# Causal mask from one shared row and an on-chip triangle, and the last two experts weighed one at a time, in an eight-core decoder block with a product-key expert layer

## The edit

The mask input is gone. Its row for a core (which keys are hidden from all 32 own tokens) is appended to the tensor of norm weights, 256 numbers on each of 4 partitions. TensorE spreads this row over the scores with a one-row matmul against ones, and two matmuls of 32 columns add a triangle for the own keys, which VectorE makes near the start out of the distance tile. At the end, the last two gathers (`LATE = 2`) are each weighed alone: dot, gelu, weigh and the wait of TensorE go by one expert, not by two; `share_of` counts the weighings.

```diff
--- before.py
+++ after.py
@@ -52,12 +52,18 @@
     return sum(low_by_pool(m) == by_pool for m in range(SPLIT0, n + 1))
 
 
+def share_of(g):
+
+    late = GATHERS - LATE
+    return g // GROUP if g < late else late // GROUP + g - late
+
+
 def home(g):
 
     return (UNITS // 2 + g) % HOMES
 
 
-def block_kernel(nc, all_T, stream, keys, hidden, gains, experts, out):
+def block_kernel(nc, all_T, stream, keys, gains, experts, out):
     f32, f32r, u32, i32 = mybir.dt.float32, mybir.dt.float32r, mybir.dt.uint32, mybir.dt.int32
     ALU, ACT, AX = mybir.AluOpType, mybir.ActivationFunctionType, mybir.AxisListType
     ctx = ExitStack()
@@ -94,8 +100,9 @@
         iota = sb("iota", [P, TOPK], i32)
         ident = sb("ident", [P, P])[:, :]
         same = sb("same", [P, P])[:, :]
-        mask = sb("mask", [OWN, 2, T])
-        gains_sb = sb("gains_sb", [GROUPS, P + 2 * QUARTER])
+        tri = sb("tri", [OWN, OWN])
+        gains_sb = sb("gains_sb", [GROUPS, P + 2 * QUARTER + T])
+        hidden = gains_sb[0:1, P + 2 * QUARTER:P + 2 * QUARTER + T]
         ones = sb("ones", [P, P])
         stats = sb("stats", [P, 64])
...
@@ -285,7 +292,6 @@
                     load_pair(n)
                 if n == V0:
                     sp.dma_start(gains_sb[:, :], gains).then_inc(gains_loaded, 16)
-                    sp.dma_start(mask[:, :, :], hidden.rearrange("p (b t) -> p b t", t=T)).then_inc(mask_loaded, 16)
                 if n in (CONV0, UNITS - 4):
 
                     sp.wait_ge(x_summed, 1)
@@ -427,10 +433,10 @@
                 act.activation(gates[:, r, :], best[:, r, :], ACT.Exp, bias=neg_peak[:, r:r + 1],
                                accum_out=gate_sum[:, r:r + 1]).then_inc(gates_ready, 1)
 
-            def gelu_group(g):
-
-                act.wait_ge(dot_ready, g + GROUP)
-                act.activation(gelu[:, g:g + GROUP], dots[:, g:g + GROUP], ACT.Gelu, scale=ffn_rstd
+            def gelu_group(g, size=GROUP):
+
+                act.wait_ge(dot_ready, g + size)
+                act.activation(gelu[:, g:g + size], dots[:, g:g + size], ACT.Gelu, scale=ffn_rstd
                                ).then_inc(gelu_ready, 1)
 
             score_round(0)
@@ -444,8 +450,10 @@
             score_round(1)
             gate_round(1)
             act.preload_act_table(ACT.Gelu)
-            for g in range(AHEAD, GATHERS, GROUP):
+            for g in range(AHEAD, GATHERS - LATE, GROUP):
                 gelu_group(g)
+            for g in range(GATHERS - LATE, GATHERS):
+                gelu_group(g, 1)
             act.preload_act_table(ACT.Sqrt)
             act.wait_ge(up_used, GATHERS)
             act.activation(end_squares[:, :], end_ps, ACT.Square, accum_out=end_square).then_inc(end_squared, 1)
@@ -469,6 +477,7 @@
             dve.tensor_scalar(ident, distance[:, :], float(P), None, ALU.is_equal).then_inc(consts_ready, 1)
             link(dve.tensor_scalar(distance_in_group[:, :], distance[:, :], OWN - 1, None, ALU.bitwise_and))
             dve.tensor_scalar(same, distance_in_group[:, :], 0.0, None, ALU.is_equal).then_inc(consts_ready, 1)
+            dve.tensor_scalar(tri[:, :], distance[0:OWN, 0:OWN], float(P), NEG, ALU.is_gt, ALU.mult).then_inc(tri_ready, 1)
 
             dve.wait_ge(x_loaded, 16)
             for k in range(0, KC, 2):
@@ -633,19 +642,19 @@
                 dve.scalar_tensor_tensor(down_of(g), down_of(g), 1.0, x_wide[:, :, :].rearrange("p c n -> p (c n)"),
                                          ALU.mult, ALU.mult, accum_out=dots[:, g:g + 1]).then_inc(dot_ready, 1)
 
-            def weigh(g):
-
-                part = slice(g, g + GROUP)
-                dve.wait_ge(gelu_ready, g // GROUP + 1)
+            def weigh(g, size):
+
+                part = slice(g, g + size)
+                dve.wait_ge(gelu_ready, share_of(g) + 1)
                 dve.tensor_tensor(shares[:, part, :], shares[:, part, :],
-                                  gelu[:, part].unsqueeze(2).to_broadcast([P, GROUP, OWN]),
+                                  gelu[:, part].unsqueeze(2).to_broadcast([P, size, OWN]),
                                   ALU.mult).then_inc(spread_ready, 1)
 
-            def dot_group(g):
-
-                for i in range(GROUP):
+            def dot_group(g, size=GROUP):
+
+                for i in range(size):
                     dot(g + i)
-                weigh(g)
+                weigh(g, size)
 
             choose(0)
             share(0)
@@ -658,8 +667,10 @@
             dve.tensor_scalar(late_rows[:, 0, :], late, 2.0, None, ALU.mult)
             dve.tensor_scalar(late_rows[:, 1, :], late, 2.0, 1.0, ALU.mult, ALU.add).then_inc(late_ready, 1)
             share(1)
-            for g in range(AHEAD, GATHERS, GROUP):
+            for g in range(AHEAD, GATHERS - LATE, GROUP):
                 dot_group(g)
+            for g in range(GATHERS - LATE, GATHERS):
+                dot_group(g, 1)
 
             dve.wait_ge(end_squared, 1)
             link(dve.tensor_tensor(result[:, :], end_ps, gain_final[:, :], ALU.mult))
@@ -771,10 +782,11 @@
                     done.then_inc(qb_turned, 1)
                 if n == CH0 + 1:
 
-                    pe.wait_ge(mask_loaded, 16)
-
                     pe.wait_ge(k_ready, 2)
-                    pe.matmul(att_ps, same[0:OWN, :], mask[:, :, :], start=True, stop=False)
+                    pe.matmul(att_ps, ones[0:1, :], hidden.unsqueeze(1).to_broadcast([1, 2, T]), start=True, stop=False)
+                    pe.wait_ge(tri_ready, 1)
+                    for b in range(2):
+                        pe.matmul(att_ps[:, b, HALO:HALO + OWN], same[0:OWN, :], tri[:, :], start=False, stop=False)
                     pe.wait_ge(q_ready, 1)
                     for h in range(HEADS):
                         rows, at = slice(HD * (h % 2), HD * (h % 2) + HD), h % 4 * OWN
@@ -851,8 +863,7 @@
 
             def sum_up(g):
 
-                if g % GROUP == 0:
-                    pe.wait_ge(spread_ready, g // GROUP + 1)
+                pe.wait_ge(spread_ready, share_of(g) + 1)
                 wait_up(pe, g)
                 quarters(spread[:, g // TOPK, g % TOPK, :], up_of(g), end_ps, False, g == GATHERS - 1
                          ).then_inc(up_used, 1)
...
@@ -937,11 +948,11 @@
         others = [t for t in range(T) if t not in own and t not in halo][:T - HALO - OWN]
         order = np.concatenate([halo, own, others])
         rows = np.where(order[:, None] >= 0, x[order], np.zeros((1, 1), x.dtype))
-        hidden = (order[None, :] > own[:, None]) | (order[None, :] < 0)
-        mask = np.tile(np.where(hidden, NEG, 0.0).astype(np.float32), (1, 2))
+        hidden = np.where((order > own[-1]) | (order < 0), NEG, 0.0).astype(np.float32)
         in_maps.append({
-            "all_T": feature_major(rows), "hidden": mask, **shared})
-    names = ["all_T", "stream", "keys", "hidden", "gains", "experts"]
+            "all_T": feature_major(rows), "gains": np.concatenate([gains, np.tile(hidden, (GROUPS, 1))], axis=1),
+            **shared})
+    names = ["all_T", "stream", "keys", "gains", "experts"]
     nc = bacc.Bacc("TRN2", target_bir_lowering=False, num_devices=CORES)
     args = [nc.dram_tensor(f"in_{k}", in_maps[0][k].shape, mybir.dt.from_np(in_maps[0][k].dtype),
                            kind="ExternalInput").ap() for k in names]
...
```

More of the change, by code:

```diff
@@ L196, in block_kernel @@
         keys_loaded = [sem(f"keys_loaded{r}") for r in range(ROUNDS)]
[L197 to L200, removed]
+        x_loaded, gains_loaded, own_turned, own_ready, out_stored = map(
+            sem, ("x_loaded", "gains_loaded", "own_turned", "own_ready", "out_stored"))
+        unit_used, memsets_done, iota_ready, consts_ready, tri_ready = map(
+            sem, ("unit_used", "memsets_done", "iota_ready", "consts_ready", "tri_ready"))
         gains_spread, gains_ready = map(sem, ("gains_spread", "gains_ready"))
@@ L928 @@
     shared = {
-        "stream": stream, "keys": keys, "gains": gains,
+        "stream": stream, "keys": keys,
         "experts": np.concatenate([np.asarray(peer_down)[0], np.asarray(peer_up)[0]], axis=1),
```

## The program it belongs to

```python
h = rmsnorm(x, norm_mix_g)
b_gate, c_gate, h_c, q, k, v = split(h @ w_in)
# conv group: y = b_gate * causal_dwconv3(c_gate * h_c)
# attention group: 8 heads of 64; a key after the query gets NEG before the softmax
s_own = einsum("hqd,hjd->hqj", q, k) * scale
s_own = where(k_pos <= q_pos, s_own, NEG)
x = x + concat(rmsnorm(y_conv), rmsnorm(y_attn)) @ w_out
# experts: per token and head the 16 best of 128 x 128 product keys
hn = rmsnorm(x, norm_ffn_g)
eidx, g = top16(hn @ w_query, keys), softmax(top scores)   # 8 heads
act = gelu(einsum("chkd,cd->chk", expert_down[eidx], hn))  # exact gelu
x = x + einsum("chk,chkd->cd", g * act, expert_up[eidx])
out = rmsnorm(x, final_norm_g)
```

## The kernel as it stood

| | before |
|---|---|
| median of 3 executions | 194.85 us (194.7 to 194.87) |
| profiled execution | 194.94 us |
| span of the slowest core (core 3) | 193.1 us |
| spans of the eight cores | 190.8 to 193.1 us |
| busy: TensorE / VectorE / ScalarE / GpSimd | 101.8 / 86.1 / 39.2 / 49.5 us |
| moved by DMA | 61.17 MB, mean 317 GB/s |
| chain that ended last | DMA 64%, TensorE 25%, issue 4%, VectorE 3%, GpSimd 1%, ScalarE 1% |

### One profiled run, no edit

How to read it: one execution, slowest core, us unless ns; L and a number is a source line. 1 busy time by engine, 2 the same in 40 slices (tenths; PEclk the granted TensorE clock), 3 DMA queues, 4 the chain that set the end, 5 groups by cost and what they waited for, 6 DMA issues and landing times.

```text
span 193.1 us, 2111 instructions; the slowest of 8 cores (190.8 to 193.1 us)
## 1 busy us (share of the span) xinstructions
PE 101.8 (53%) x826; PEld 52.7 (27%) x826; DVE 86.1 (45%) x213; ACT 39.2 (20%) x71; POOL 49.5 (26%) x43
## 2 busy tenths in 40 slices
PE   0049999999998674590525200755144413442162
PEld 0039997874243231220101100211011100111021
DVE  1165908000024610972533698884525443453551
ACT  2177226203062031013004003010000000000031
POOL 1000540400000000260444233345435252547000
PEclk9999886998899999555765555555555555555555
DMA  5999999999999999999999999999999999999930
GB/s 138 271 304 335 346 333 338 341 344 355 324 345 347 326 347 347 343 339 292 310 336 344 334 350 334 346 350 327 336 343 344 344 343 343 339 348 308 293 156 27
DMA packets 9138, 61.17 MB, mean 317 GB/s; under 512 B 1028, under 2 KB 1156, under 8 KB 2216
## 3 DMA queue, kind: packets, MB, share of 16 engines
q0 software_dynamic: 4896, 33.56, 51.4%
q1 hardware_dynamic: 4232, 27.49, 42.8%
HBM read 60.91 MB, written 0.13 MB: 316 GB/s over the span
## 4 chain that ended last, share of the span: by engine, by line
DMA 64%; PE 25%; issue 4%; DVE 3%; POOL 1%; ACT 1%; SPq 0%; POOLq 0%; DVEq 0%; ACTq 0%
DMA ring<-in_experts,expert 43%; DMA ring<-in_stream 16%; DMA ring<-in_experts,late_rows 6%; PE psum L680 4%; PE psum L695 3%; PE psum L741 2%; PE psum L761 2%; PE psum L742 2%; PE psum L743 2%; PE psum L705 2%; PE psum L704 2%; PE psum L703 2%; DVE ring L633 1%; POOL ring L332 1%; PE psum L724 1%
## 5 line engine op out<-in xcount | busy, mean ns | idle before, releaser
L680 PE MATMUL psum<-ring,spread 128*32 128x256 f32 x256 | 30.3, 622 | 61.7 <-DVE spread L640 61.7
L322 POOL DMA_INDIRECT ring<-in_experts,expert x30 | 36.8, 1227 | 95.8 <-DMA ring<-in_experts,expert 46.6
L633 DVE SCALAR_TENSOR_TENSOR ring<-ring,x_wide 128x1024 f32<-128x1024 f32 x32 | 38.9, 1225 | 35.4 <-DMA ring<-in_experts,expert 34.8
L680 PEld LDWEIGHTS psum<-ring,spread 128*32 128x32 f32 x256 | 9.3, 155 | 82.1 <-DVE spread L640 75.0
L433 ACT ACTIVATE gelu<-dots,stats 128x2 f32<-128x2 f32 x16 | 4.7, 296 | 78.1 <-DVE ring L633 78.1
L680 PE MATMUL psum<-ring,ffn_T 128*32 128x256 f32 x128 | 12.2, 510 | 9.3 <-DMA ring<-in_stream 8.9
L259 POOL TENSOR_TENSOR lo<-ring,hi 128x1024 fp32r<-128x1024 f32 x3 | 7.2, 2394 | 30.1 <-ACT hi L353 30.1
L695 PE MATMUL psum<-h_T,ring 128*128 128x256 f32 x16 | 5.6, 525 | 12.1 <-DMA ring<-in_stream 12.1
L502 DVE TENSOR_REDUCE stats<-psum 128x2 f32<-128x512 f32 x1 | 0.7, 692 | 19.3 <-PE psum L781 19.3
L353 ACT ACTIVATE hi<-ring 128x1024 fp32r<-128x1024 f32 x7 | 7.4, 1052 | 8.4 <-PE psum L705 3.4
L761 PE MATMUL psum<-ring,h_T 128*64 128x512 f32 x32 | 8.4, 633 | 0.0
(11 more groups left out here) (158 smaller groups left out, 143.9 us busy)
## 6 DMA issues: line engine op xcount, KB each, us to landing
ring<-in_stream SPq DMA_DIRECT2D x23, 1024.0 KB, 20.7
x_cols<-in_all_T SPq DMA_DIRECT2D x1, 1038.0 KB, 8.0
squares_keys<-in_keys SPq DMA_DIRECT2D x2, 512.0 KB, 18.0
ring<-in_stream SPq DMA_DIRECT2D x2, 512.0 KB, 18.7
ring<-in_experts,expert POOLq DMA_INDIRECT x30, 11.5
out_x<-x_att SPq DMA_DIRECT2D x1, 128.0 KB, 1.7
mask<-in_hidden SPq DMA_DIRECT2D x1, 64.0 KB, 15.4
ring<-in_experts,late_rows POOLq DMA_INDIRECT x4, 10.6
```

The lines of the kernel that those rows point to most:

```text
L322: pool.indirect_dma_start(ring[:, 2 * home(g):2 * home(g) + 2, :].rearrange("p a d -> p (a d)"), None, experts, bass.IndirectOffsetOnAxis( ...
L633: dve.scalar_tensor_tensor(down_of(g), down_of(g), 1.0, x_wide[:, :, :].rearrange("p c n -> p (c n)"), ALU.mult, ALU.mult, accum_out=dots[ ...
L680: done = pe.matmul(target[c * OWN:(c + 1) * OWN, :], left, rows[:, c * QUARTER:(c + 1) * QUARTER], start=start, stop=stop)
```

## Forecast, written ahead of the run

The prediction took the end as bound by data, then by a serial tail behind the last down rows. Tail 0.65 plus mask 0.2 gave 0.85 us off 194.85: 194.0 us, range 193.4 to 194.7.

## Measured

Change in run time: -0.35%.

| | before | after |
|---|---|---|
| median (7 executions each) | 194.77 us (194.63 to 194.9) | 194.01 us (193.79 to 194.56) |
| ratio | | 0.9965, 95% interval 0.9951 to 0.9979 |
| profiled execution | 194.94 us | 194.56 us |
| span of its slowest core | 193.1 us (core 3) | 192.8 us (core 7) |
| moved by DMA | 61.17 MB | 61.11 MB |

The changed kernel is 0.35% faster, 0.76 us, inside the predicted range and close to the predicted 194.0 us. With the changed kernel and its two parts beside the kernel before on one chip it was 0.9972 (0.9958 to 0.9985).

The account below looks back on a forecast made before the run.

Parts of the forecast that it names:

- 0.65 us from the tail: Behind the last down rows: weighing singly shortens the last sum by 0.86 us; slowest core gains 0.3 to 0.9, likeliest 0.65.
- The price of order: Before the last dot, VectorE must await expert 30's gelu and weigh it: about 0.6 us, free where it stood idle.
- The mask: 0.2 us: On the busy DMA queues: 64 KB leave, 4 KB return with the weights; 0.2 us gained at 317 GB/s.
- The added matmuls: On TensorE near 51 us: two matmuls of 32 columns add at most 0.3 us, counted as nothing, loads issued far ahead.

## Looking back

### Why the time was forecast rightly and the way to it was not

**The measured outcome.** The change made the kernel 0.35% faster (194.77 to 194.01 us), because two small gains add: without the mask's 64 KB the DMA engines, busy for nearly the whole span, reach their last transfer earlier, and with the last two experts weighed singly TensorE adds the last up rows 0.13 us sooner after they land. On one chip, beside a kernel before of 194.95 us, the mask part alone took 194.59, the single weighing alone 194.62, and both 194.37 us. The mask part is the better supported: two runs at 0.998 (0.9964 to 0.9996) and 0.9988 (0.9976 to 1.0001), and loading the mask four more times cost 1.0 us by the medians, 1.2 us by the ratio. The single weighing alone measured 0.9993 (0.9973 to 1.0013) and 0.9988 (0.997 to 1.0005), 0.14 and 0.33 us by the medians, 0.07 and 0.17 us by the mean span of the cores. Neither ratio separates it from nothing, but its traces show what it can give: the final square stood 1.27 to 1.28 us behind the landing of the last up rows on every core, against 1.40 us in the mean before. How the gain divides between the parts is not settled more finely than that.

**The step that failed: 0.65 us from the tail.** The prediction held that the transfers end the wait with the last down rows, and that from there on only arithmetic stands before the end. It read that two experts' sum took 1.98 us and one's 1.12 us, took 0.86 us off the path behind the last down rows, and gave some of it back for the wait of VectorE. The sum did shrink to 1.11 us. But this treats the up rows as landed, and the last of them landed 2.44 to 2.68 us behind the last down rows. In the kernel before they were just no limit: both sums stood behind the pair's weighing, and letting them use rows that had long landed changed nothing (195.69 against 195.58 us). There both sums were asked for some 1.9 us after the start of the last dot product (184.06, then 185.94 us on core 5), and the second began 0.07 to 0.31 us behind the landing of its rows. With single weighing the first is asked for before that dot begins, and there TensorE met the transfer: it stood 0.8 to 1.9 us with a finished weighing, on all eight cores. So the last dot to the final square shrank from 3.88 to only 3.76 us. With the whole change and both sums on rows that had landed (its output leaves out the up rows of the last two experts) it shrank to 2.96 us, and the mean span of a core by 1.04 us, 0.21 us of it the mask part's. This shows that the arithmetic of the tail was right (0.92 us) and that what ate it was the wait for late rows. The evidence is the traces and the mean span; by the ratio, 0.9958 (0.9936 to 0.998), that kernel is not separated from the changed one. The lesson: when an engine is asked for work earlier, look at the landing time of every operand, also of one that waited for nobody before.

It is the landing of the very last up rows that holds the end. On all 32 cores of the four traces with single weighing and the real rows, the last sum started 0.14 us behind that landing, and the final square followed 1.27 to 1.28 us behind it. The sum before it on TensorE does not hold it: two sums in a row start 0.85 us apart where no transfer is awaited, and here they started 1.20 to 1.30 us apart, as their rows landed. So the first sum's wait is a sign of the limit and not the limit; what could be won was the slack of the last one.

**The price of order.** The prediction charged up to 0.6 us for weighing the first expert before the last dot. The delay is there: after the change the last dot started straight behind the weighing on five of eight cores (core 7: weighing at 185.11, dot at 185.22 us), and with a DMA wait of only 0.16 to 0.53 us before it on the other three. But the end of the chain holds neither; the later landing of the up rows hides it. With the sums on landed rows it shows: on the slowest core the last dot product began 0.5 us behind the landing of its rows.

**The mask: 0.2 us.** Forecast from 64 KB less, 4 KB more, at 317 GB/s. Measured 0.39 and 0.36 us by the medians, 0.21 and 0.26 us by the mean span of the cores. The two parts of the evidence bear the mechanism out: the DMA engines are busy for nearly the whole span, so the time of a load taken out early comes back at the end, and the tail is as long as before (3.88 us with the mask part alone). Five masks instead of one cost 1.0 to 1.2 us for 256 KB, 0.26 to 0.3 us for each 64 KB against 0.2 us at the mean rate. The Trainium skill, page "DMA: Bandwidth & Descriptors", section "Anatomy of one DMA — SWDGE (gpsimd) path", fits the time of a DMA that GpSimd issues as about 2.0 us fixed plus its bytes at 436 GB/s; the mask's load is issued by SyncE. An estimate from that page's slope alone, with the fixed part hidden, is 0.15 us for an added 64 KB. The measured 0.26 to 0.3 us is nearly twice that, and the measurement decides. Why it is above the bytes at the mean rate (2 KB rows, 32 partitions, or four more issues ahead of the stream) was not tried.

**The added matmuls.** The prediction counted nothing for them. The triangle's records took 0.6 us near 50 us, some 0.45 us of it on top of the bare matmul, where at most 0.3 us were allowed, and the mask part as a whole still came out ahead, with the DMA engines busy for 0.99 to 1.03 of the 6 us from 46 us on, on the eight cores. It held that loads issued far ahead would absorb this; no run isolated it.

**Why the sum came out close.** 0.85 us was forecast and 0.76 measured (0.58 us by the medians when it was run again, at 0.9972). That is partly luck: against the medians of the parts run alone the tail was put 0.3 to 0.5 us too high, the mask 0.15 to 0.2 us too low, and the first comparison of the whole change came out higher than the second.

### What to carry to other kernels

Shortening the work behind one transfer exposes the next: before you count a gain at the end of a kernel, list when each operand of the work there lands and how long before its use (here 0.07 to 0.31 us for the last), and test the size of the wait by letting the consumer read something that landed long ago. Where the DMA engines are busy from start to end, a transfer taken out early can be worth its time at the end, here 0.2 to 0.4 us for 64 KB. For effects of 0.2%, measure the parts and the whole beside each other on one chip, and look at the mean over the cores as well as at the slowest.

### What the runs showed of the hardware

A matmul against one partition's row of 512 columns took 693 to 809 ns a record on core 7 of the changed kernel, the same as against 32 partitions on core 3 of the kernel before. With both waits satisfied, three experts' sums ran without a break on TensorE (24 records in 2.79 us on core 0 of the kernel whose last sums read landed rows), and two took 1.93 us in the kernel before. In the changed kernel the two last sums took 2.31 to 2.37 us from the start of the first to the end of the second, with a gap of 0.15 to 0.21 us between them. That gap is the landing of the second one's rows, 1.23 to 1.29 us behind the first one's: each sum started 0.14 us behind its landing. An estimate from this: 512 KB of up rows in 1.25 us is 419 GB/s for the last gather, against the mean of 317 GB/s.

The issue of the four late gathers by GpSimd is a serial stretch of its own: on core 7 of the changed kernel they began at 171.73, 173.27, 174.50 and 176.57 us, and the third record lasted 1.80 us against 0.94 for the fourth; the up rows of the last landed 10.7 us after that. The Trainium skill, page "DMA: Bandwidth & Descriptors", section "Why a DMA increments its semaphore by 16 and not by 1", says that a DMA's engines finish independently and only the full count means that all data has landed; the traces here show the full landing alone, and it is that which TensorE waits for, although each of its four matmuls of an expert reads only a quarter of every row.
